# Projecting keys and one query tile first, from x transposed by the host and normalised on leaving PSUM

## The diff under test

The host passes x transposed (feature by token) and g_pre as a column. The weight tiles `ka` and the first `qa` are projected first, feature block by feature block over all tokens into six PSUM banks, from x scaled by g_pre but not by the token's 1/rms. The squares are summed over the feature blocks on ScalarE and VectorE and over the partitions by matmul; 1/rms is spread over the partitions by transposes, and multiplies these two tiles, and the token-major results, on their way out of PSUM. x itself is rescaled, token tile by token tile, after the token-major products of each tile (GpSimd adds its two parts, VectorE multiplies, ScalarE and VectorE split it again). The transposes of x go. The projection stage then begins with weight tile 2 (sub 6); the next eight subs, `rows_done`, and two subs before attention instead of six follow. The third and fourth weight tiles are loaded early, and the fifth is the first one behind SyncE's wait for `rows_done`, where before it was the fourth.

```diff
-S_P2, S_P3, S_P4 = 3 * FIRST["km"], 3 * FIRST["za"], 3 * FIRST["om"]
+S_KM, S_P3, S_P4 = 3 * FIRST["km"], 3 * FIRST["za"], 3 * FIRST["om"]
+S_P2 = S_KM + 2
+F_TILES = 2
+S_F = 3 * F_TILES
...
-    plan = {-1: [POS[("in", 0)]]}
-    for j in range(NJ - 1):
+    plan = {}
+    for j in range(F_TILES, NJ - 1):
...
+        for u, (off, w) in enumerate(SUBS):
+            sp.dma_start(xT_raw[:, 0, off:off + w], i["x_T"][:, 0, off:off + w]).then_inc(s(f"x0_ld{u}"), 16)
+        for kk in range(1, KT):
+            sp.dma_start(xT_raw[:, kk, :], i["x_T"][:, kk, :]).then_inc(s(f"x_ld{kk}"), 16)
+            load_first(sp, kk)
+        for g in range(4):
             sp.dma_start(wt_raw[:, 2 * g:2 * g + 2, :], i["w_tok"][:, 2 * g:2 * g + 2, :]).then_inc(s(f"wt_ld{g}"), 16)
...
-            wait(sp, "w_lo", n - 1)
+            wait(sp, "w_lo", n - 1 - F_TILES)
...
-        wait(sp, "wt_split_d", 3)
-        wait(sp, "wt_split_p", 3)
-        load_w(0)
-        load_w(1)
+        wait(sp, "w0_lo", KT)
+        load_w(2)
+        load_w(3)
...
-        load_w(2)
         wait(sp, "rows_done", 1)
...
-        for n in range(3, len(SEQ)):
+        for n in range(4, len(SEQ)):
...
+        def first_tiles():
+            for kk in range(KT):
+                for pas in range(3):
+                    wt, xt = (w_lo if pas == 1 else w_hi), (xl if pas == 2 else xh)
+                    if pas == 0:
+                        wait(pe, "w0_hi", kk + 1)
+                    if pas == 1:
+                        wait(pe, "w0_lo", kk + 1)
+                    if pas == 2:
+                        wait(pe, "xl_ready", kk + 1)
+                    for u, (off, w) in enumerate(SUBS):
+                        if pas == 0:
+                            wait(pe, "xh_ready", u + 1 if kk == 0 else 3 + kk)
+                        for j in range(F_TILES):
+                            last = mm(ps[:, 3 * j + u, 0:w], wt[:, j, kk * P:(kk + 1) * P], xt[:, kk * T + off:kk * T + off + w],
+                                      start=(kk == 0 and pas == 0), stop=(kk == KT - 1 and pas == 2))
+                            if kk == KT - 1 and pas == 2:
+                                last.then_inc(s("sub_done"), 1)
+        def square_sums():
+            wait(pe, "acc_done", KT - 1)
+            wait(pe, "ones_ready", 1)
+            for t in range(NTILE):
+                off, n = x_cols(t)
+                last = mm(ps[0:n, 7, TOK_H + 4 + t:TOK_H + 5 + t], acc[:, off:off + n], ones[:, 0:1], start=True, stop=True)
+            last.then_inc(s("ss_cols"), 1)
+        def spread_rstd():
+            wait(pe, "rstd_ready", 1)
+            wait(pe, "sub_done", S_F)
+            pe.wait_ge(s("ident_ld"), 16)
+            for t in range(NTILE):
+                off, n = x_cols(t)
+                out = ps[:, 7, off:off + n] if t < 4 else ps[:, t - 4, 368:368 + n]
+                last = nc.tensor.transpose(out, stat[0:n, NTILE + t:NTILE + t + 1].broadcast_to([n, P]), ident[0:n, 0:n])
+            last.then_inc(s("rstd_ps"), 1)
+        def token_products(t, kk, q):
...
+        def first_token_tile():
+            for q in range(2):
+                if q == 1:
+                    wait(pe, "rstd_act", 1)
+                for kk in range(KT):
+                    if q == 0 and kk == 5:
+                        spread_rstd()
+                    if q == 0:
+                        wait(pe, "wt_split_d", min(kk // 2 + 1, 3))
+                        wait(pe, "wt_split_p", kk // 6)
+                    last = token_products(0, kk, q)
+            last.then_inc(s("tok_done"), 1)
...
-                    if sub < 2:
+                    if sub < S_F + 2:
                         wait(pe, "tok_act", NC)
                         wait(pe, "tok_dve", NC)
                     else:
                         wait(pe, "proj_free", sub - 1)
+                    if sub < S_F + 3:
+                        wait(pe, "x_scaled", [3, 6, NTILE][sub - S_F])
                     if sub % 3 == 0:
-                        wait(pe, "w_lo", POS[("in", j)] + 1)
+                        wait(pe, "w_lo", POS[("in", j)] + 1 - F_TILES)
...
-        x_transpose(0)
-        for t in range(NTILE):
-                token_major(t, range(0, KT // 2))
-                x_transpose(t + 1)
-                token_major(t, range(KT // 2, KT))
-                continue
-                x_transpose(t + 1)
-            token_major(t, range(KT))
+        first_tiles()
+        square_sums()
+        first_token_tile()
+        for t in range(1, NTILE):
+            token_major(t)
...
-        project(24 * S_P2 - 24 * 9)
+        project(24 * (S_P2 - S_KM))
...
+        def x_hi(kk):
...
+            act.wait_ge(s(f"x_ld{kk}"), 16)
+            A_(xh[:, kk * T:(kk + 1) * T], xT_raw[:, kk, :], ACT.Copy, scale=g_col[:, kk:kk + 1]).then_inc(s("xh_ready"), 1)
+        def square(kk):
+            wait(act, "acc_done", kk - 2)
+            A_(acc[:] if kk == 0 else sq[:, kk % 2, :], xT_raw[:, kk, :], ACT.Square).then_inc(s("sq_ready"), 1)
...
+            wait(act, "xsc_ready", t + 1)
+            A_(kx(xh, off, n), x_sc[:, t % 2, :, 0:n], ACT.Copy).then_inc(s("xsh_ready"), 1)
...
+        nc.scalar.dma_start(g_col[:], i["g_pre_T"]).then_inc(s("gcol_ld"), 16)
+        load_first(nc.scalar, 0)
+        for kk in range(KT):
+            x_hi(kk)
+            square(kk)
+        for g in range(4):
+            wt_hi_part(g)
+        wait(act, "rstd_ps", 1)
+        A_(rstd_b[:, 0:512], ps[:, 7, :], ACT.Copy).then_inc(s("rstd_act"), 1)
         for t in range(NTILE):
-        for sub in range(S_P2):
+            token_evac(t)
+            if t == 1:
+                split_hi(2)
+            scaled_hi(t)
...
+        def first_hi(kk):
+            dve.wait_ge(s(f"w0_ld{kk}"), 16)
+            CP(w_hi[:, :, kk * P:(kk + 1) * P], w_raw[:, :, kk * P:(kk + 1) * P]).then_inc(s("w0_hi"), 1)
+        def x_lo(kk):
+            x = xT_raw[:, kk, :]
+            wait(dve, "xh_ready", 3 + kk)
+            wait(dve, "sq_ready", kk + 1)
+            STT(out=xl[:, kk * T:(kk + 1) * T], in0=x, scalar=g_col[:, kk:kk + 1], in1=xh[:, kk * T:(kk + 1) * T].bitcast(F32),
+                op0=ALU.mult, op1=ALU.subtract).then_inc(s("xl_ready"), 1)
+        def add_squares(kk):
+            wait(dve, "acc_done", kk - 1)
+            TT(acc[:], acc[:], sq[:, kk % 2, :], ALU.add).then_inc(s("acc_done"), 1)
+        def wt_lo_part(g):
+            wait(dve, "wt_hi_a", g + 1)
+            r = slice(2 * g, 2 * g + 2)
+            TT(wt_lo[:, r, :], wt_raw[:, r, :], wt_hi[:, r, :].bitcast(F32), ALU.subtract).then_inc(s("wt_split_d"), 1)
+        def mean_squares():
+            wait(dve, "ss_cols", 1)
+            c0 = TOK_H + 4
+            TS(stat[:, NTILE:NTILE + NC], ps[:, 7, c0:c0 + NC], 1.0 / D, EPS, ALU.mult, ALU.add)
+            TS(stat[0:T_S, NTILE + NC:2 * NTILE], ps[0:T_S, 7, c0 + NC:c0 + NTILE], 1.0 / D, EPS, ALU.mult, ALU.add).then_inc(s("ms_ready"), 1)
+        def first_evac():
+            wait(dve, "rstd_ps", 1)
+            CP(rstd_b[:, 512:T_P].rearrange("p (b t) -> p b t", b=4), ps[:, 0:4, 368:368 + P])
+            step(CP(rstd_b[:, T_P:T], ps[:, 4, 368:368 + T_S]))
+            wait(dve, "rstd_act", 1)
+            for sub in (4, 5, 0, 1, 2, 3):
+                j, (off, w) = sub // 3, SUBS[sub % 3]
+                dst = kaT[:, off:off + w] if j == 0 else qaT[:, 0, off:off + w]
+                TT(dst, ps[:, sub, 0:w], rstd_b[:, off:off + w], ALU.mult).then_inc(s("proj_free"), 1)
+        def x_scale(t):
             off, n = x_cols(t)
+            x = x_sc[:, t % 2, :, 0:n]
+            wait(dve, "xsum_ready", t + 1)
+            TT(x, x, rstd_b[:, off:off + n].unsqueeze(1).broadcast_to([P, KT, n]), ALU.mult).then_inc(s("xsc_ready"), 1)
...
+        for kk in range(KT):
+            first_hi(kk)
+            x_lo(kk)
+            if kk >= 1:
+                add_squares(kk)
         wt_lo_part(0)
         wt_lo_part(1)
+        wt_lo_part(2)
+        mean_squares()
+        first_evac()
+        wait(dve, "xl_ready", KT)
+        CP(x_hl_s[:].rearrange("p k a t -> p a k t"), x_hl[:].rearrange("p a (k t) -> p a k t", k=KT)[:, :, :, T_P:T]).then_inc(s("xs_ready"), 1)
+        for t in range(NTILE):
+            token_evac(t)
+            x_scale(t)
+            scaled_lo(t)
...
+        for kk in range(KT):
+            wait(pool, "w0_hi", kk + 1)
+            wk = slice(kk * P, (kk + 1) * P)
+            Q.tensor_tensor(w_lo[:, :, wk], w_raw[:, :, wk], w_hi[:, :, wk].bitcast(F32), ALU.subtract).then_inc(s("w0_lo"), 1)
+        wait(pool, "wt_hi_a", 4)
+        Q.tensor_tensor(wt_lo[:, 6:KT, :], wt_raw[:, 6:KT, :], wt_hi[:, 6:KT, :].bitcast(F32), ALU.subtract).then_inc(s("wt_split_p"), 1)
+        wait(pool, "ms_ready", 1)
+        for r in (stat[:, NTILE:NTILE + NC], stat[0:T_S, NTILE + NC:2 * NTILE]):
+            last = rsqrt(r, r)
+        last.then_inc(s("rstd_ready"), 1)
         for t in range(NTILE):
```

(201 more changed lines are left out.)

31 lines of the change are left out of this document (removed).

## What the kernel has to compute

```python
def _layer(x, g_pre, w_in, ...):
    xn = x * rsqrt(mean(x * x) + eps) * g_pre
    qa, ka, va, za, qm, km, vm, om, zm, ig, fg = split(xn @ w_in)
    a_out = sliding_window_attention(qa, ka, va, sinks) * silu(za)
    m_out = sigmoid(om) * rms(mlstm(qm, km, vm, ig, log_sigmoid(fg))) * silu(zm)
    return x + rms(concat(a_out, m_out) @ w_out, g_post)
```

## Where the time went without the edit

| quantity | value |
|---|---|
| median of 3 runs | 570.67 us (569.93 to 570.79) |
| the profiled execution: time, span | 569.42 us, 567.6 us |
| TensorE matmul busy | 548.4 us, 97% of the span |
| VectorE, ScalarE, GpSimd busy | 248.9, 199.9, 135.7 us |
| granted TensorE clock | 0.998 |
| matmul busy in 0 to 25 us | 14.54 us |
| matmul busy in 25 to 100 us | 75.00 us |
| matmul busy in 100 to 150 us | 48.72 us |

### One profiled run, no edit

One profiled execution on the slowest core, in us unless ns is written; L12 is line 12 of the kernel. 1 busy time (PEld: TensorE's weight loads), 2 busy tenths in 40 slices (PEclk: granted clock), 3 DMA queues, 4 the chain that ended last, 5 costly groups with the idle time before them and its releaser, 6 DMA issues.

```text
span 567.6 us, 10440 instructions
## 1 busy us (share of the span) xinstructions
PE 548.4 (97%) x4354; PEld 506.7 (89%) x4354; DVE 248.9 (44%) x468; ACT 199.9 (35%) x542; POOL 135.7 (24%) x148
## 2 busy tenths in 40 slices
PE   3999999999999999999999999999999999999996
PEld 2999999999988988889898989899999998888874
DVE  4743214900356565611276767425334327042223
ACT  3342223113254545432565654244322234011011
POOL 3510021112323333431113131245322220011001
PEclk9999999999999999999999999999999999999999
DMA  8431006131142122013233321321123215044321
GB/s 317 146 103 63 1 3 219 70 113 38 38 135 62 63 64 63 24 39 96 74 94 113 91 73 37 100 75 38 39 74 97 90 37 186 0 160 137 108 97 55
DMA packets 34166, 48.72 MB, mean 86 GB/s; under 512 B 3888, under 2 KB 25456, under 8 KB 34104
## 3 DMA queue, kind: packets, MB, share of 16 engines
q1 hardware_dynamic: 25544, 43.80, 23.7%
q10 hardware_dynamic: 8576, 4.26, 2.7%
HBM read 40.48 MB, written 8.56 MB: 86 GB/s over the span
## 4 chain that ended last, share of the span: by engine, by line
PE 74%; DVE 15%; ACT 6%; DMA 2%; issue 1%; POOL 0%; SPq 0%; ACTq 0%; DVEq 0%; POOLq 0%
PE ps L551 36%; PE ps L490 8%; PE ps L492 8%; PE ps L491 8%; ACT prob L954 4%; DVE mx L1239 2%; DVE pT L1254 2%; DVE prob L1227 2%; DVE mx L1240 2%; PE ps L702 2%; PE ps L510 1%; PE ps L714 1%; PE ps L678 1%; PE ps L704 1%; PE ps L495 1%
## 5 line engine op out<-in xcount | busy, mean ns | idle before, releaser
L551 PE MATMUL ps<-x_hl,w_hi 128*128 128x368 f32 (+1 forms) x1200 | 300.0, 330 | 1.3 <-POOL w_lo L329 1.3
L551 PEld LDWEIGHTS ps<-x_hl,w_hi 128*128 128x128 f32 x1200 | 210.2, 188 | 7.9 <-issue 6.4
L551 PE MATMUL ps<-x_hl,w_lo 128*128 128x368 f32 (+1 forms) x600 | 197.1, 329 | 0.0
L551 PEld LDWEIGHTS ps<-x_hl,w_lo 128*128 128x128 f32 x600 | 112.7, 188 | 0.1
L329 POOL TENSOR_TENSOR w_lo<-w_raw,w_hi 128x1024 fp32r<-128x1024 f32 x14 | 33.8, 2415 | 86.0 <-ACT w_hi L864 86.0
L490 PE MATMUL ps<-wt_hi,x_hl 128*128 128x324 f32 x128 | 41.7, 325 | 2.2 <-DVE x_hl L1114 1.5
L954 ACT ACTIVATE prob<-prob,nmx 128x160 f32<-128x160 f32 x64 | 26.7, 417 | 46.6 <-DVE sd L1242 46.6
L492 PE MATMUL ps<-wt_hi,x_hl 128*128 128x324 f32 x128 | 40.5, 316 | 0.0
L491 PE MATMUL ps<-wt_lo,x_hl 128*128 128x324 f32 x128 | 40.4, 316 | 0.0
L1575 POOL TENSOR_TENSOR qmT<-qmT,sg 128x368 f32<-128x368 f32 (+1 forms) x24 | 25.0, 1042 | 57.8 <-DVE sg L1428 36.4
L1525 POOL TENSOR_TENSOR prob<-prob,rden 128x640 f32<-128x640 f32 x16 | 20.1, 1255 | 63.9 <-DVE rden L1248 63.9
(11 more groups left out here) (221 smaller groups left out, 804.9 us busy)
## 6 DMA issues: line engine op xcount, KB each, us to landing
w_raw<-in_w_in_tiles SPq DMA_DIRECT2D x25, 512.0 KB, 3.9
x_raw<-in_x_prompt SPq DMA_DIRECT2D x8, 512.0 KB, 4.4
w_raw<-in_w_out_tiles SPq DMA_DIRECT2D x8, 512.0 KB, 3.2
x_res<-in_x_prompt SPq DMA_DIRECT2D x8, 512.0 KB, 4.4
out_y_prompt<-y_out SPq DMA_DIRECT2D x7, 512.0 KB, 2.9
wt_raw<-in_w_tok SPq DMA_DIRECT2D x4, 648.0 KB, 9.3
Cs<-in_state_C SPq DMA_DIRECT2D x16, 128.0 KB, 2.2
Gt<-r_rows ACTq DMA_DIRECT2D x8, 256.0 KB, 3.5
```

The source lines that it names most:

```text
L551: last = mm(ps[:, 6 + sub % 2, 0:w], wt, xt, start=(at_ == 0), stop=(at_ == 23))
```

## On the chip

The kernel now needs 1.9% more time.

The changed kernel takes 581.72 us (median of 4 runs, 578.78 to 582.83) against 570.57 us: slower by 1.9%, ratio 1.0189 with a 95% interval of 1.0148 to 1.0231. The profiled execution is one of the longer ones: span 581.0 us against 567.6 us, 13.4 us more. The forecast was 574.0 us, 568.5 to 580.5.

What follows compares the result with a forecast made beforehand. TensorE was taken to bound the kernel, with the gate rows setting one stretch. A start 10 us shorter, then about 14 us idle and 1 us of transposes, summed to 3.3 us slower: 574.0 us, range 568.5 to 580.5.

Steps and rivals of the forecast that it cites:

- The stall: Ahead of the fifth weight tile: five subs, 20 us of work, for the same 35 us; TensorE idles about 14 us.
- The start: Up to the ninth token tile: six subs end near 31 us, token tiles at 97.5 us, 10 us won.
- VectorE's passes: In the start's feature blocks: two passes over 1088 columns, scaled from 1.51 us for 1296, take 2.6 us a block.
- The direction: Whole kernel: slower, chance 0.73; same 0.10, faster 0.17.
- the predicted +3.3: At the gate rows' stretch: 138.5 us after the change against 135.2 before, so 3.3 us slower.

## Review

### Why the kernel became slower, and what the prediction missed

The main cause is the place of one load. A weight tile is projected in three subs, each 24 products and 4 us of TensorE's work. The changed kernel does two weight tiles ahead of the token-major stage, so that only five subs, 20 us of work, are left between the gates' transposes and the first tile whose load SyncE issues behind its wait for the gate rows. The gate rows need about 25 us, and loading and splitting the tile 8 us more. TensorE stood idle for 11.9 us, and 2.8 us after it went to a clock at half its rate. With that one load put ahead of the wait the kernel took 565.4 us instead of 581.7, and is then 0.7% faster than the kernel before (570.3). Of the 18.3 us between the two profiled executions 13.8 are the wait and the clock behind it, and 2.2 lie in the start, whose code is the same and whose clock came back sooner in that trace. With only the late load, and none of the rest of the change, the old kernel went to 582.7.

**The stall: foreseen, slightly too long.** The prediction put 14 us of idleness there; it was 11.9. It let 36 us pass from the end of sub 6, the first sub behind the token-major stage, to the split fifth weight tile, after the 35.4 us that the same steps took behind sub 0 in the kernel before; after the change it was 33.5 (108.0 to 141.5). One reason is in the traces. In the kernel before, GpSimd split a weight tile for 2.8 us while VectorE did eight short scans for the gate rows, and they took 3.18 us; after the change GpSimd had nothing to split then, and they took 1.10. They took 1.10 also in the old kernel with the late load alone, where GpSimd was silent too.

**The clock: missing from the sum.** The prediction counted idle time at its length. The 72 products behind it took 14.84 us instead of 12.1. With extra products to fill the wait, and the wait no shorter, they took 12.11 at a granted clock of 1.00, and the kernel 579.5 us. The first token tile, too, ran partly at half clock (0.50 from 36 to 44 us).

**The start: the term that was mis-sized.** The prediction let the first token tile take 11.5 us behind the first six subs (7.2 of work, 4.3 of waits) and end at 42.5 us, with 10 us won. The six subs ended near 32.7 us instead of 31, the tile took 16.7 us and ended at 49.4, and 3.8 us were won. Each link of the waits was longer than assumed. VectorE's three splits of the token-major weights were done at 38.7 us instead of 36.3 (31.7 + 3 x 1.51), one of them waiting 2.75 us behind GpSimd. The power that makes 1/rms, 8 columns and 1 column wide, took 2.2 us; the prediction had no row for it at that width. The nine spreading transposes took 2.27 us, at half clock. With the fifth tile's load put ahead of the wait, where the clock was back at 1.00 from 40 us on, they took 1.28, and the tile ended at 47.3 us; that is 2.1 us sooner, of which the six subs had already brought 0.4. So some 1.7 us of the miss are the clock's, and the same code has been seen to run without them.

The prediction scaled VectorE's passes from a row taken while GpSimd had only a power of one column to do (1.51 us for 1296 columns), although the same chain of the kernel before had a longer one a few microseconds on:

```profile
17.98 2.80 DVE wt_lo L1134
```

With GpSimd writing zeros in place of its subtractions, on top of the early load of the fifth tile, the six adds of 1.83 us fell to 1.28, and the kernel took 561.2 us instead of 565.4. A lock fits this: on the Trainium skill's page "SBUF — State Buffer", section "SBUF: two separate sides", VectorE operations with two inputs in SBUF and GpSimd operations that read SBUF take one port pair in turns, each for a whole instruction. The trace agrees: 0.55 us more for the add behind a subtraction of GpSimd, 1.05 more for that subtraction behind VectorE's pass before it, and nothing more for VectorE's first split of 1296 columns (1.50 us) beside GpSimd's zeros.

**The mLSTM stage: not foreseen, and only partly explained.** From attention's first scores to the end the changed kernel lost 2.8 us, 2.0 of them in a longer wait at the head of the mLSTM stage, the layer's recurrent part (2.3 against 0.3), and the granted clock was 0.83 in the 10 us around it. Its first loads were issued 7 us ahead of the stage instead of 12. But starting attention two subs earlier, on top of the early load, left the time at 565.5 us: that wait fell from 1.3 to 0.3 us, and one of 1.1 us came up ahead of the first scores. Why the wait was 2.3 us in one kernel and 1.3 in the other stays open.

The direction and the mechanism of the stall held; the size did not. From the predicted +3.3: start +6.5 (sub 6 ended at 108.0 us and not at 101.5), the way from there to the fifth tile -2.5 (33.5 for 36), clock +2.8, the rest of the kernel +2.8 make +12.9, against the 13.4 us of the profiled executions; 0.5 us is assigned to nothing.

### What to carry to other kernels

When work is moved from behind a long wait to in front of it, count what is left to fill that wait, and look at which loads an in-order queue holds back behind it: here five subs stood where eight had been. Price an idle stretch of TensorE at its length plus the half-rate stretch after it. Take the duration of a VectorE pass from rows in which GpSimd does what it will do in the new place.

### What the runs showed of the hardware

- After waits of 11.9, 11.6 and 9.9 us, TensorE came back at a granted clock of 0.50: 72 products in 14.84 and 14.54 us, 66 in 13.94, against 12.11 and 10.90 at 1.00. 66 products whose result nobody used, put into such a wait, kept the clock at 1.00.
- The clock also fell without a long wait: in the start, after 18 products of one column (2.05 us) and a wait of 1.2 us, it was 0.50 from 36 to 44 us; in the trace with the early load, where the code up to there is the same, it was 1.00 again from 40 us on.
- A wait in one engine's queue spread to another: ScalarE, 15.6 us in line behind the loaded tile, had not emptied the bank that TensorE needed next, so TensorE was held by two waits at once.
- Where VectorE and GpSimd wait for each other, the trace counts the wait as busy time: GpSimd's subtraction of 256 columns showed as 0.73 or 1.78 us, VectorE's split of 1296 columns as 1.50 or 4.25.
- GpSimd's power of 8 columns and then of 1 column took 2.2 us together, 1.66 of it for the 8.
